# Seven-product pairs of feed-forward columns: product order 1 5 6 2 7 3 4, with shared sums grown in PSUM on copies made by ScalarE

## The chip, the core and the metric

One core of one Trainium2 chip runs one program. The metric is the device time of one execution, in microseconds (us). TensorE (PE in the profile) multiplies, VectorE (DVE), ScalarE (ACT) and GpSimd (POOL) do the element-wise work, and SyncE (SP) issues the loads of weights.

## What is computed

Two transformer blocks in sequence over 512 tokens of width 1024; the second block also carries 256 context tokens through most of its layers. What matters here is the feed-forward sublayer of the second block (inner width 2816):

```python
def swiglu(h, w1, w2):
    a, b = jnp.split(h @ w1, 2, axis=-1)
    return (jax.nn.silu(a) * b) @ w2

def ffn_sublayer(x, m, i, g, w1, w2):
    return x + HALF_STEP * m[:, 3 * i + 2, None] * swiglu(mod_norm(x, m, i, g), w1, w2)

x = ffn_sublayer(x, m, 0, norm_g[l, 0], ffn_w_in[l, 0], ffn_w_out[l, 0])
xc = ffn_sublayer(xc, mc, 0, norm_g[l, 0], ffn_w_in[l, 0], ffn_w_out[l, 0])
```

The rows `m` and `mc` come from a matrix-vector product (`silu(c) @ w_mod`) whose weights are read a row of 128 x 512 at a time.

## The kernel before

Every product is split into high and low halves for precision: three matmuls (high by high, high by low, low by high) stand for one. All engines run hand-ordered queues; each instruction waits on counting semaphores.

Four feed-forward sublayers lie in the second block. Three of them take tokens and context together as two halves of 384 columns; they are called a0, b0 and a1 here. Their 22 pairs of output columns (an a and a b block of 128) are worked off in six parts of 3, 4, 4, 4, 3 and 4 pairs (`parts_of`). The first part (`PLAIN`) uses ordinary products. In the other five parts, 19 pairs per sublayer and 57 in all, each pair is a group of seven products (`seven` in `tensor`, `scalar` and `vector`) instead of eight: a two by two block scheme in which some products multiply sums of weight blocks by sums of activation blocks. Each product is four inner steps of three matmuls with 384 columns. After each part comes the output projection of that part (`residual`), in four pairs of output blocks, each with four results: two for the tokens (X, 512 columns) and two for the context (C, 256 columns). VectorE adds these into X and C (L2566).

PSUM has eight banks. TensorE hands them out from a list, first in first out (`take`, `give`, L815). Before the change each of the seven products takes a bank of its own, and VectorE combines the products with seven additions (L3023): a1 = 1 + 2, u = 1 + 6, b1 = u + 5, u = u + 7, b2 = u + 5, b1 = b1 + 3, a2 = u + 4. ScalarE copies product 1 out of PSUM, takes Silu of a1 and a2 in SBUF, and writes the high halves of the gated products into Gh; VectorE multiplies (gates) and writes the low halves (L3032).

Weights come in chunks by SyncE into three raw slots (`sync`); a slot is free when VectorE has written the low halves that read it (`lo` of unit 2 for a group's first chunk, of unit 3 for its second), and for the first chunk when GpSimd has made the sum for product 4. GpSimd makes the sums of weight blocks for products 5, 6, 7 and 4 of the next group in that order (L3450, from rawb into SUMa), ScalarE makes high halves (`high_halves`, hib) and VectorE low halves (`low_halves`, lob, L2383), up to five products ahead of the one that TensorE is in.

Beside all this VectorE reduces rows of the modulation weights (L2409, MRa or MRb): three rows with each pair of an output projection (two in a part of three pairs), one row with each group of seven. Three row buffers go round. ScalarE issues the loads of rows (`mod_more`, L1660 to 1672), those that one step has used at the next step: in an output projection with each pair, in a group of seven at the fifth of its products (`pos == 4`).

## Time and profile before

| | us |
|---|---|
| median of 3 runs | 3347.58 (3343.74 to 3355.9) |
| the profiled execution, its own time | 3347.27 |
| its span from first to last instruction | 3345.5 |
| TensorE busy | 3238.1 (97%) |
| VectorE busy | 2444.6 (73%) |
| ScalarE busy | 1278.2 (38%) |
| GpSimd busy | 627.0 (19%) |
| granted clock of TensorE, mean | 0.987 |

A row of a timeline gives start, duration, engine, line, operation, output and inputs; "x2" is two in a row. A duration counts from issue, so of two back to back the second begins some 0.07 us before the first one's end. Behind a row stands in brackets how long the engine was idle before it, and what ended the wait. A group of the costliest instructions gives the busy time in total and the mean in ns.

### The profile page before, as it was taken

Reading aid. Unit: us, or ns where it says so; the run is one execution under the profiler, and the core shown is the slowest. Engines: PE = TensorE matmul, PEld = TensorE weight load, DVE = VectorE, ACT = ScalarE, POOL = GpSimd, SP = SyncE. Lnnn points to the kernel's source line nnn. Section 1 sums busy time; section 2 is a strip of 40 time slices with the busy share of each in tenths; the row PEclk is TensorE's granted clock in tenths of the full one; section 3 lists DMA queues with packets and bytes.
Section 4 is the critical chain, followed back from the end, with each engine's and each line's share of the span. In section 5 each row is a group of like instructions: output and inputs, shape, how many; then the busy total and the mean of one; then the engine's idle time right before and its main releaser. Section 6 shows DMA issues by size and latency. Waiting matters only on the chain. (4 is left out here: it accounts for less than half of the span.)

```text
span 3345.5 us, 45701 instructions
## 1 busy us (share of the span) xinstructions
PE 3238.1 (97%) x18042; PEld 2877.2 (86%) x18042; DVE 2444.6 (73%) x4483; ACT 1278.2 (38%) x2257; POOL 627.0 (19%) x657
## 2 busy tenths in 40 slices
PE   7989999999999999999999999999999999999998
PEld 6788778888999998877799999989999978788887
DVE  5576578888898898576788889888877865753333
ACT  4475543333332234345533333443333343533222
POOL 0100011112522221301052222143222213100000
PEclk9999999999999999999999999999999999999999
DMA  5201245554233333533213433322333243123332
GB/s 176 64 20 51 77 158 184 170 188 142 67 119 115 104 105 98 154 95 85 73 57 104 126 107 111 95 76 86 120 114 117 91 122 94 49 83 98 96 99 78
DMA packets 381928, 348.89 MB, mean 104 GB/s; under 512 B 17440, under 2 KB 338336, under 8 KB 381200
## 3 DMA queue, kind: packets, MB, share of 16 engines
q1 hardware_dynamic: 337696, 250.74, 24.8%
q0 software_dynamic: 17232, 46.84, 4.7%
q10 hardware_dynamic: 26784, 48.37, 4.5%
q8 instruction: 142, 2.33, 0.3%
q14 instruction: 74, 0.61, 0.1%
HBM read 339.60 MB, written 2.10 MB: 102 GB/s over the span
## 5 line engine op out<-in xcount | busy, mean ns | idle before, releaser
L824 PE MATMUL ps<-Hh,hib 128*128 128x512 f32 (+2 forms) x2672 | 955.9, 358 | 12.2 <-DVE Hl L2516 5.9
L824 PE MATMUL ps<-Hl,hib 128*128 128x512 f32 (+2 forms) x2672 | 946.0, 354 | 0.0
L824 PE MATMUL ps<-Hh,lob 128*128 128x512 f32 (+2 forms) x2672 | 945.7, 354 | 0.0
L1608 ACT ACTIVATE hib<-rawb 128x1024 fp32r<-128x1024 f32 (+2 forms) x589 | 508.9, 873 | 607.7 <-PE ps L824 606.8
L2381 DVE TENSOR_TENSOR lob<-rawb,hib 128x1024 fp32r<-128x1024 f32 (+2 forms) x361 | 441.4, 1226 | 383.7 <-ACT hib L1608 381.7
L824 PEld LDWEIGHTS ps<-Hh,hib 128*128 128x128 f32 x2672 | 507.8, 190 | 74.0 <-DVE Hl L2516 11.0
L824 PEld LDWEIGHTS ps<-Hh,lob 128*128 128x128 f32 x2672 | 507.6, 190 | 52.3
L824 PEld LDWEIGHTS ps<-Hl,hib 128*128 128x128 f32 x2672 | 508.3, 190 | 49.7 <-issue 1.0
L824 PE MATMUL ps<-Gha,hib 128*128 128x512 f32 (+1 forms) x704 | 238.0, 338 | 3.0 <-DVE lob L2381 1.9
L824 PE MATMUL ps<-Gla,hib 128*128 128x512 f32 (+1 forms) x704 | 237.3, 337 | 0.0
L824 PE MATMUL ps<-Gha,lob 128*128 128x512 f32 (+1 forms) x704 | 236.7, 336 | 0.0
L2383 DVE TENSOR_TENSOR lob<-rawb,hib 128x512 fp32r<-128x512 f32 x228 | 223.0, 988 | 11.1 <-ACT hib L1608 10.5
L3023 DVE TENSOR_TENSOR Tm<-Tm,ps 128x384 f32<-128x384 f32 x399 | 216.5, 548 | 17.7 <-PE ps L824 11.4
L824 PE MATMUL ps<-Ghb,hib 128*128 128x512 f32 (+1 forms) x528 | 187.5, 355 | 0.9 <-DVE lob L2381 0.6
L824 PE MATMUL ps<-Glb,hib 128*128 128x512 f32 (+1 forms) x528 | 187.1, 354 | 0.0
L824 PE MATMUL ps<-Ghb,lob 128*128 128x512 f32 (+1 forms) x528 | 186.8, 354 | 0.0
L2566 DVE SCALAR_TENSOR_TENSOR X<-ps,CF,X 128x512 f32<-128x512 f32 x176 | 125.0, 743 | 47.3 <-PE ps L824 47.3
L824 PE MATMUL ps<-Eha,hib 128*128 128x384 f32 x456 | 152.7, 335 | 3.7 <-DVE lob L2383 3.7
L824 PE MATMUL ps<-Ela,hib 128*128 128x384 f32 x456 | 152.3, 334 | 0.0
L824 PE MATMUL ps<-Eha,lob 128*128 128x384 f32 x456 | 152.3, 334 | 0.0
L824 PEld LDWEIGHTS ps<-Gha,hib 128*128 128x128 f32 x704 | 133.6, 190 | 19.1 <-DVE lob L2381 3.4
L824 PEld LDWEIGHTS ps<-Gha,lob 128*128 128x128 f32 x704 | 133.4, 190 | 14.2
(330 smaller groups left out, 5759.4 us busy)
## 6 DMA issues: line engine op xcount, KB each, us to landing
rawb<-in_ffn_w_in SPq DMA_DIRECT2D x114, 512.0 KB, 3.9
rawb<-in_ffn_w_out SPq DMA_DIRECT2D x76, 512.0 KB, 3.4
rawb<-in_w_in SPq DMA_DIRECT2D x74, 512.0 KB, 3.7
rawb<-in_w_ff SPq DMA_DIRECT2D x64, 512.0 KB, 3.8
rawb<-in_ffn_w_in SPq DMA_DIRECT2D x124, 256.0 KB, 3.3
MRa<-in_w_mod_t ACTq DMA_DIRECT2D x117, 256.0 KB, 3.3
MR<-in_w_mod_t POOLq DMA_DIRECT2D x112, 256.0 KB, 3.5
MRb<-in_w_mod_t ACTq DMA_DIRECT2D x59, 256.0 KB, 3.2
```

The lines of the kernel that those rows point to most:

```text
L824: return e.matmul(out, lhsT, rhs, start=start, stop=stop)
L1608: return e.activation(out, src, f, **k)
L2381: e.tensor_tensor(lob_of(x.chunk), raw_of(x.chunk), hib_of(x.chunk), ALU.subtract).then_inc(*done(("lo", x.u)))
L2383: e.tensor_tensor(by_q(half_of(lob, x)), weights_source(x.cross.name[0], x), by_q(half_of(hib, x)), ALU.subtract).then_inc(*done(("lo", x.u)))
L2566: m = e.scalar_tensor_tensor(o, y, cf, o, ALU.mult, ALU.add)
L3023: e.tensor_tensor(slot(to), a, b, op).then_inc(*done(*keys))
```

## The change

The seven products of a group go in the order 1 5 6 2 7 3 4 and share three banks, named a, e and b, all taken at the group's start. Product 1 goes into a. ScalarE copies a into b (`spread`). Product 6 is added by TensorE onto that copy in b; ScalarE copies that sum to SBUF as u (`copied`). Product 2 is added onto a, 7 onto b, 4 onto b, and 3 onto e, which holds product 5; ScalarE copies product 5 to SBUF first (`kept`, slot p5). ScalarE takes Silu straight from PSUM. VectorE is left with two additions: p5 + b after product 7 (`two`), and u + e after product 3. TensorE waits for the copy that must precede each product. Bank b must be one whose last use wrote at least 384 columns (`over=HALF`); a context result of 256 columns doesn't count. Product 1 waits until both a and b are free. VectorE's row reduction in a group (`mod_step(1)`) moves from the end of the fifth product's step to the third product's step; ScalarE's row loads stay at the fifth.

```diff
-ORDER = [1, 2, 6, 5, 7, 3, 4]
+ORDER = [1, 5, 6, 2, 7, 3, 4]
+BANK = {1: "a", 2: "a", 6: "b", 7: "b", 4: "b", 5: "e", 3: "e"}
...
-            def take(*key):
-                b, before = free.pop(0)
+            def take(*key, columns=0, over=0):
+
+                n = next(n for n, (b, _) in enumerate(free) if written[b] >= over)
+                b, before = free.pop(n)
+                written[b] = columns or over
...
             def seven(N, name):
 
+                b = {"a": take("o", name, "a", columns=HALF), "e": take("o", name, "e", columns=HALF),
+                     "b": take("o", name, "b", over=HALF)}
+                after = {6: ("spread", name), 7: ("copied", name), 2: ("spread", name), 3: ("kept", name), 4: ("two", name)}
                 for x in P[name].units:
-                    b, before = take("o", name, x.m)
+                    o = ps[:, b[BANK[x.m]][0], 0:HALF]
                     w.wait_ge(*at("lo", x.u))
-                    freed(before)
+                    if x.m == 1:
+                        freed(b["a"][1])
+                        freed(b["b"][1])
+                    elif x.m == 5:
+                        freed(b["e"][1])
+                    else:
+                        w.wait_ge(*at(*after[x.m]))
...
+                        e.matmul(o, wh, acts_sum(N, 0, x.m, q), start=x.m in (1, 5) and q == 0, stop=False, skip_group_check=True)
...
+                    if x.m in (2, 3, 4):
+                        give("o", name, BANK[x.m])
...
                     if x.m == 1:
+                        w.wait_ge(*at("full", name, 1))
+                        act(product("b"), product("a"), ACT.Copy).then_inc(*done(("spread", name)))
+                    elif x.m == 5:
+                        tmp("seven", name, "p5")
+                        w.wait_ge(*at("full", name, 5))
+                        act(slot("p5"), product("e"), ACT.Copy).then_inc(*done(("kept", name)))
+                    elif x.m == 6:
                         tmp("seven", name, "u")
-                        w.wait_ge(*at("full", name, 1))
...
-                        gate("a1")
+                        w.wait_ge(*at("full", name, 6))
+                        act(slot("u"), product("b"), ACT.Copy).then_inc(*done(("copied", name)))
+                    elif x.m == 2:
+                        gate("a1", "a", 2)
                     elif x.m == 4:
                         high("a1", 0)
-                        gate("a2")
+                        gate("a2", "b", 4)
...
-                    if m == 1:
+                    if m == 5:
+                        tmp("seven", name, "p5")
+                    elif m == 6:
                         tmp("seven", name, "u")
+                        mod_step(1)
                     elif m == 2:
...
+                    elif m == 7:
+                        w.wait_ge(*at("full", name, 7))
+                        w.wait_ge(*at("kept", name))
+                        add("p5", slot("p5"), product("b"), ("two", name))
+                    elif m == 3:
+                        w.wait_ge(*at("full", name, 3))
                         w.wait_ge(*at("copied", name))
-                        add("a1", slot("u"), product(2), ("free", "o", name, 2), ("whole", name, "a1"))
...
+                        add("u", slot("u"), product("e"), ("free", "o", name, "e"))
                         own()
...
-                    if pos == 4:
-                        mod_step(1)
```

VectorE's queue at the first group after an output projection (a0, third part), before the change, right behind the update of X and C by the projection's last pair: lob are low halves, Tm<-Tm,ps the additions, and "ISA MRa" is the group's row reduction, which waits for its row.

```order
L2383 TENSOR_TENSOR lob<-rawb,hib 128x512 [waits act] x2
L2383 TENSOR_TENSOR lob<-SUMa,hib 128x512 [waits act]
L3023 TENSOR_TENSOR Tm<-Tm,ps 128x384 [waits pe]
L2383 TENSOR_TENSOR lob<-rawb,hib 128x512 [waits act]
L3023 TENSOR_TENSOR Tm<-Tm,ps 128x384 [waits pe]
L2383 TENSOR_TENSOR lob<-rawb,hib 128x512 [waits act]
L3023 TENSOR_TENSOR Tm<-Tm,ps 128x384 [waits pe,dve]
L2383 TENSOR_TENSOR lob<-SUMa,hib 128x512 [waits act]
L3023 TENSOR_TENSOR Tm<-Tm,ps 128x384 [waits pe]
L3023 TENSOR_TENSOR Tm<-Tm,ps 128x384 [waits dve]
L2409 ISA MRa,M<-MRa 128x512 [waits row1]
```

The same queue of VectorE after the change, with that update of X and C at its head:

```order
L2595 SCALAR_TENSOR_TENSOR X<-ps,CF,X 128x512 [waits pe] x2
L2595 SCALAR_TENSOR_TENSOR C<-ps,CF,C 128x256 [waits pe] x2
L2412 TENSOR_TENSOR lob<-rawb,hib 128x512 [waits act] x2
L2412 TENSOR_TENSOR lob<-SUMa,hib 128x512 [waits act]
L2412 TENSOR_TENSOR lob<-rawb,hib 128x512 [waits act]
L2438 ISA MRa,M<-MRa 128x512 [waits row1]
L2438 ISA M 128x1
L2438 ISA MRa,M<-MRa 128x512
L2438 ISA M 128x1
L2412 TENSOR_TENSOR lob<-SUMa,hib 128x512 [waits act] x2
L3051 TENSOR_TENSOR Tm<-Tm,ps 128x384 [waits pe]
```

The row reduction now stands ahead of the group's first addition instead of behind five of them.

ScalarE's queue over the same group, before the change, up to the load of the next rows (DMA):

```order
L1608 ACTIVATE Tm<-ps 128x384 [waits pe]
L1608 ACTIVATE hib<-SUMa 128x512 [waits pool]
L1608 ACTIVATE hib<-rawb 128x512 [waits raw0,raw2,pe]
L1608 ACTIVATE Tm<-Tm 128x384 [waits dve]
L1608 ACTIVATE hib<-rawb 128x512 [waits pe]
L1608 ACTIVATE hib<-SUMa 128x512 [waits pool,pe]
L1672 DMA MRa<-in_w_mod_t 128x512 x3
```

And after the change, where ps<-ps is the copy from bank a into bank b:

```order
L1627 ACTIVATE ps<-ps 128x384 [waits pe]
L1627 ACTIVATE hib<-SUMa 128x512 [waits pool]
L1627 ACTIVATE Tm<-ps 128x384 [waits pe]
L1627 ACTIVATE hib<-rawb 128x512 [waits raw0,raw2]
L1627 ACTIVATE Tm<-ps 128x384 [waits pe]
L1627 ACTIVATE hib<-SUMa 128x512 [waits pool]
L1627 ACTIVATE Tm<-ps 128x384 [waits pe]
L1627 ACTIVATE hib<-SUMa 128x512 [waits pool]
L1691 DMA MRa<-in_w_mod_t 128x512 [waits dve] x3
```

The load of the rows has kept its place, behind the high halves for two groups' products and the group's fourth product.

ScalarE's queue in the projection ahead of it, before the change: the high halves of the coming group's first four products, in two pairs.

```order
L1608 ACTIVATE hib<-rawb 128x512 [waits raw1,raw0,pe]
L1608 ACTIVATE hib<-rawb 128x512
L1672 DMA MRa<-in_w_mod_t 128x512 [waits dve] x3
L1608 ACTIVATE hib<-SUMa 128x512 [waits pool,pe]
L1608 ACTIVATE hib<-SUMa 128x512
```

After the change the raw block of product 2 (the last row) comes with the second pair instead of the first, and so does its low half on VectorE, which frees a raw slot:

```order
L1627 ACTIVATE hib<-rawb 128x512 [waits raw1,raw0,pe]
L1627 ACTIVATE hib<-SUMa 128x512 [waits pool]
L1691 DMA MRa<-in_w_mod_t 128x512 [waits dve] x3
L1627 ACTIVATE hib<-SUMa 128x512 [waits pool,pe]
L1627 ACTIVATE hib<-rawb 128x512
```

The raw block that stood second of the four now stands last.

## Rows read from the trace of the kernel before

**Rows 1.** The page, busy time of each engine, share of the span, instructions

```profile
PE 3238.1 (97%) x18042; PEld 2877.2 (86%) x18042; DVE 2444.6 (73%) x4483; ACT 1278.2 (38%) x2257; POOL 627.0 (19%) x657
```

**Rows 2.** Stretches from first to last seven-product group: length, busy time, clock; a0, b0, a1

```profile
880.17:1289.80 409.63, 403.87 (x2320) 387.26 (x2319) 367.60 (x658) 133.21 (x240) 109.97 (x72) 1.00 0.35 104
1738.13:2145.70 407.57, 403.62 (x2320) 387.39 (x2319) 366.33 (x652) 134.07 (x241) 109.38 (x72) 1.00 0.35 106
2268.48:2670.65 402.17, 402.17 (x2320) 387.50 (x2319) 324.43 (x544) 136.21 (x241) 105.94 (x72) 1.00 0.35 107
```

**Rows 3.** Timeline of TensorE, a0's third part: first, second and fifth product

```profile
971.86 0.34 PE L824 MATMUL ps<-Hh,hib 128*128 128x384 f32 x1
...
973.95 0.33 PE L824 MATMUL ps<-Hh,hib 128*128 128x384 f32 x1
...
981.61 0.44 PE L824 MATMUL ps<-Eha,hib 128*128 128x384 f32 x1 [1.26 <-DVE lob L2383]
```

**Rows 4.** Timeline of VectorE around that part's start

```profile
956.78 0.69 DVE L2409 CUSTOM_DVE_ANT_0 MRa<-MRa 128x512 f32<-128x512 f32 x1 [1.06 <-DMA MRa<-in_w_mod_t]
...
957.40 1.77 DVE L2409 CUSTOM_DVE_ANT_0 MRa<-MRa 128x512 f32<-128x512 f32 x1
...
970.64 1.28 DVE L2383 TENSOR_TENSOR lob<-SUMa,hib 128x512 fp32r<-128x512 f32 x2
...
972.45 1.77 DVE L2409 CUSTOM_DVE_ANT_0 MRa<-MRa 128x512 f32<-128x512 f32 x1
...
978.78 1.40 DVE L2566 SCALAR_TENSOR_TENSOR X<-ps,CF,X 128x512 f32<-128x512 f32 x2
...
980.88 1.28 DVE L2383 TENSOR_TENSOR lob<-rawb,hib 128x512 fp32r<-128x512 f32 x2
```

**Rows 5.** Timeline of GpSimd, the sums for that part's first and second group

```profile
951.96 1.30 POOL L3450 TENSOR_TENSOR SUMa<-rawb 128x512 f32<-128x512 f32 x1 [29.66 <-DMA rawb<-in_ffn_w_in]
...
972.14 1.52 POOL L3450 TENSOR_TENSOR SUMa<-rawb 128x512 f32<-128x512 f32 x1 [13.53 <-DVE lob L2383]
```

**Rows 6.** Timeline of SyncE, the loads of the second chunk of those two groups

```profile
947.84 0.37 SPq L3512 DMA_DIRECT2D rawb<-in_ffn_w_in  x1
...
964.96 0.37 SPq L3512 DMA_DIRECT2D rawb<-in_ffn_w_in  x1
```

**Rows 7.** Timeline of VectorE, the last pair's update at other parts' starts

```profile
885.17 1.40 DVE L2566 SCALAR_TENSOR_TENSOR X<-ps,CF,X 128x512 f32<-128x512 f32 x2
...
1233.23 1.39 DVE L2566 SCALAR_TENSOR_TENSOR X<-ps,CF,X 128x512 f32<-128x512 f32 x2
...
2360.92 1.40 DVE L2566 SCALAR_TENSOR_TENSOR X<-ps,CF,X 128x512 f32<-128x512 f32 x2
```

**Rows 8.** Stretches of two parts, as in rows 2: a0's last, a1's third

```profile
1231.40:1289.80 58.40, 58.40 (x340) 58.40 (x339) 51.58 (x78) 23.66 (x43) 17.86 (x12) 1.00 0.24 73
2360.14:2451.80 91.66, 91.66 (x530) 87.76 (x529) 72.89 (x127) 29.71 (x52) 24.46 (x18) 1.00 0.37 115
```

**Rows 9.** Timeline of ScalarE's queue: loads of rows in the projection and the group

```profile
953.29 1.30 ACTq L1672 DMA_DIRECT2D MRa<-in_w_mod_t  x3
...
983.35 0.34 ACTq L1672 DMA_DIRECT2D MRa<-in_w_mod_t  x1
```

**Rows 10.** Groups of instructions in a0: busy us, mean ns, idle before

```profile
L1608 ACT ACTIVATE Tm<-ps 128x384 f32<-128x384 f32 x19 | 9.1, 477 | 3.7 <-PE ps L824 3.7
L3023 DVE TENSOR_TENSOR Tm<-Tm,ps 128x384 f32<-128x384 f32 x132 | 71.5, 547 | 2.1
```

**Rows 11.** Timeline of TensorE, two long idle times elsewhere in the program

```profile
1335.15 0.50 PE L824 MATMUL ps<-hib,Hh 128*128 128x512 f32 x1 [3.32 <-DVE lob L2381]
...
2835.25 0.39 PE L824 MATMUL ps<-near_maskr,identr 128*128 128x256 f32 x1 [3.03 <-ACT near_PTt L1608]
```

**Rows 12.** Stretches right behind those two idle times, columns as in rows 2

```profile
1335.70:1339.00 3.30, 3.30 (x9) 2.58 (x8) 2.96 (x3) 0.00 (x0) 1.57 (x3) 0.50 0.62 183
2835.25:2839.40 4.15, 4.15 (x25) 3.14 (x25) 3.92 (x14) 1.59 (x4) 0.00 (x0) 1.00 0.02 4
```

More of the change, by code:

```diff
@@ L809, in tensor @@
             free = [(b, None) for b in range(8)]
+            written = [0] * 8
             later = []
@@ L933, in gemm @@
                 s_ = P[name]
-                got = {o: take("o", name, o) for o in s_.outs}
+                got = {o: take("o", name, o, columns=columns_of(o)) for o in s_.outs}
                 last = s_.chunks[-1]
@@ L1037, in seam @@
             def seam(keys_, acts):
-                got = {key: {o: take("o", key, o) for o in P[key].outs} for key in keys_}
+                got = {key: {o: take("o", key, o, columns=columns_of(o)) for o in P[key].outs} for key in keys_}
                 for last in (False, True):
@@ L2120, in slot, with product, gate @@
                     return Tm[:, get("tmp", "seven", name, which)[0], 0:HALF]
-                def gate(which):
-                    w.wait_ge(*at("whole", name, which))
-                    act(slot(which), slot(which), ACT.Silu).then_inc(*done(("swsilu", name, which)))
+                def product(which):
+                    return ps[:, bank("o", name, which), 0:HALF]
+                def gate(which, bank_, m):
+                    tmp("seven", name, which)
+                    w.wait_ge(*at("full", name, m))
+                    act(slot(which), product(bank_), ACT.Silu).then_inc(*done(("free", "o", name, bank_), ("swsilu", name, which)))
                 def high(which, t):
@@ L2139, in seven @@
                     if x.m == 1:
-                        tmp("seven", name, "u")
-                        w.wait_ge(*at("full", name, 1))
-                        act(slot("u"), ps[:, bank("o", name, 1), 0:HALF], ACT.Copy).then_inc(
-                            *done(("free", "o", name, 1), ("copied", name)))
-                    elif x.m == 6:
-                        gate("a1")
+                        w.wait_ge(*at("full", name, 1))
[5 more added lines that the diff above has]
+                    elif x.m == 6:
+                        tmp("seven", name, "u")
+                        w.wait_ge(*at("full", name, 6))
+                        act(slot("u"), product("b"), ACT.Copy).then_inc(*done(("copied", name)))
+                    elif x.m == 2:
+                        gate("a1", "a", 2)
                     elif x.m == 4:
                         high("a1", 0)
-                        gate("a2")
+                        gate("a2", "b", 4)
                         left.append(lambda: high("a2", 1))
@@ L3016, in slot, with product @@
                     return Tm[:, get("tmp", "seven", name, which)[0], 0:HALF]
-                def product(m):
-                    w.wait_ge(*at("full", name, m))
-                    return ps[:, bank("o", name, m), 0:HALF]
+                def product(which):
+                    return ps[:, bank("o", name, which), 0:HALF]
                 def add(to, a, b, *keys, op=ALU.add):
@@ L3039, in seven @@
                     m = x.m
-                    if m == 1:
+                    if m == 5:
+                        tmp("seven", name, "p5")
+                    elif m == 6:
                         tmp("seven", name, "u")
+                        mod_step(1)
                     elif m == 2:
-                        tmp_mine("seven", name, "a1")
-                        w.wait_ge(*at("copied", name))
-                        add("a1", slot("u"), product(2), ("free", "o", name, 2), ("whole", name, "a1"))
-                    elif m == 6:
-                        add("u", slot("u"), product(6), ("free", "o", name, 6))
-                    elif m == 5:
-                        tmp_mine("seven", name, "b1")
-                        own()
-                        add("b1", slot("u"), product(5))
-                    elif m == 7:
-                        add("u", slot("u"), product(7), ("free", "o", name, 7))
-                        tmp_mine("seven", name, "b2")
-                        own()
-                        add("b2", slot("u"), product(5), ("free", "o", name, 5))
-                    elif m == 3:
-                        add("b1", slot("b1"), product(3), ("free", "o", name, 3))
-                        own()
-                        gated("a1", "b1")
-                    else:
@@ new lines, in seven @@
+                        tmp("seven", name, "a1")
+                    elif m == 7:
[4 more added lines that the diff above has]
+                        w.wait_ge(*at("full", name, 3))
+                        w.wait_ge(*at("copied", name))
+                        add("u", slot("u"), product("e"), ("free", "o", name, "e"))
+                        own()
+                        gated("a1", "u")
+                    elif m == 4:
@@ L3063, in seven @@
                         tmp("seven", name, "a2")
-                        add("a2", slot("u"), product(4), ("free", "o", name, 4), ("whole", name, "a2"))
                         low("a1", 0)
-                        left[:] = [lambda: gated("a2", "b2"), lambda: low("a2", 1, ("g", N, part, f))]
+                        left[:] = [lambda: gated("a2", "p5"), lambda: low("a2", 1, ("g", N, part, f))]
                         while last and left:
                             left.pop(0)()
-                    if pos == 4:
-                        mod_step(1)
```

8 lines of the change are left out of this document (4 added, 4 removed).

## The prediction

> **What bounds the kernel now.** First the page: TensorE is busy for 97% of the span and VectorE for 73% [rows 1]. Taking work from VectorE can therefore pay only where TensorE waits for it. Next the three sublayers that the change touches, each from its first to its last group of seven [rows 2]. They have the same matmuls to do. In a1 TensorE is busy through the whole 402.17 us; a0 takes 409.63 and b0 407.57. All that a faster VectorE could give back there is 7.46 + 5.40 = 12.9 us, 0.4% of the time. So the upside is small, and the question is what the new waits cost TensorE.
>
> The timeline shows what VectorE is late with. A product takes 973.95 - 971.86 = 2.09 us [rows 3], a group of seven 14.6. In the third part of a0 the fifth product stands still for 1.26 us, until 981.61, for a low half that VectorE starts only at 980.88 [rows 3, 4]. The reason lies ahead of it in VectorE's queue: the last pair's update of X, at 978.78, comes 6.9 us after TensorE has gone on to the new part at 971.86. Before that stand row reductions, and those that run beside GpSimd's sums take 1.77 instead of 0.69 us [rows 4, 5]. The update is late, and today nobody waits for it: the old scheme takes the banks of the last pair only for its fifth and later products.
>
> **The change, part by part.** *Additions.* Five of seven additions go, 57 x 5 x 0.547 = 156 us of VectorE's time [rows 10]. By rows 2 at most 12.9 of that shows. I take 10, because stalls as the one at 981.61 make up most of it and the longer wait below swallows them.
>
> *Copies in ScalarE.* Two more per group at about 0.48 us [rows 10]. The first must end within product 5, the next ones within a product likewise, 2.09 us. Ahead of the first, after product 1, stands the high half of the previous group's second result, which waits for VectorE's multiplication, and that for a low half and a Silu: about 0.4 + 0.6 + 0.6 + 0.5 + 0.4 us from the end of the group before, 2.6 with the waits, so the copy ends near 3.1 of the 4.2 us it has. Cover is 1 us. If a sum of GpSimd (1.3 to 1.5 us [rows 5]) falls in front of the multiplication, up to 0.45 us per group is left over, in at most 27 groups (those in the middle of a part): 0 to 12 us. I take 0, for GpSimd's sum and that multiplication come at nearly the same moment and either may be first. A copy into PSUM has no row; the copy out of it, 0.48 us, is the nearest, and the cover bears double that.
>
> *Bank b.* This is the first large term. At a part's start the list of free banks holds the eight results of the projection's last two pairs, oldest first: X, X, C, C of the third pair, then X, X, C, C of the fourth. Banks a and e are the third pair's X results. Bank b needs 384 written columns; the two C results have 256, so b becomes the fourth pair's first X result. Product 1 waits for it, at the very start of the part. This holds for all 15 parts with groups. Price: the update of X less the part's start. With the row of today it is 978.78 + 0.70 - 971.86 = 7.6 us [rows 3, 4]. But the order of products moves something ahead of it. Product 2's low half frees the raw slot for the next group's second chunk; it now stands in the second pair of halves (in the place of the sums at 970.64) instead of the first, and the load that stood at 964.96 goes out at about 971.9 [rows 4, 6]. From load to first sum it is 951.96 - 947.84 = 4.1 us [rows 5, 6]. So the sums that run from 972.14 today begin near 976, behind the reductions. Three of these at 1.77 (the first of them at 972.45) fall back to 0.69, and a fourth, at 957.40, as well, since VectorE is no longer late at the end of the part before and that sum is made earlier: 4 x 1.08 = 4.3 us. The wait is 7.6 - 4.3 = 3.3 us. It occurs in a0's and b0's third, fourth and fifth part: 6 x 3.3 = 20 us. In the second part of each sublayer the update starts 885.17 - 880.17 = 5.0 us behind, ends at 5.7 [rows 2, 7], and with one such price less costs 4.6: 3 x 4.6 = 14. In the sixth part of a0 it ends 2.5 us behind [rows 7, 8], in b0's somewhat less, and with freed reductions between 0 and that: 2 for both. In a1 the third part's is 1.5 us behind at 2360.92 [rows 7, 8], and less than that in the later ones; with two freed reductions ahead it is not late: 0. Sum 36 us; bounds 20 (the first six alone) and 68 (no contention gone).
>
> At this point a page bears on why b can't be just any bank. The Trainium skill, page "PSUM — Partial Sum Buffer", section "The four PSUM rules", says that ScalarE's writes leave the bits alone that decide whether a matmul adds or overwrites, so a matmul adds to such a copy only in columns that an earlier matmul wrote. No run here shows it. If any free bank would do, b would be a C result of the third pair, long since read: this term would be 0 and the sum 3374.
>
> *The moved row reduction.* This is the second. In a projection each pair uses three rows, and ScalarE loads the three that replace the previous pair's. After the last pair no row is under way: the next load stands at the first group's fifth step (at 983.35 today [rows 9]). Before, VectorE's reduction stood behind five additions, later than that. Now it stands at the third step, ahead of the additions, and everything behind it waits: two low halves, and the addition "two", for which product 4 waits. ScalarE gets to the load when product 2, the fourth, is done, at 4 x 2.09 + 0.2 = 8.6 us from the start of product 1. From load to reduction it is 956.78 - 953.29 = 3.5 us [rows 4, 9]: 12.1. Two reductions of 0.61, two low halves of 0.64 and the addition of 0.55 [rows 4, 10] end at 15.2. Product 4 is due at 6 x 2.09 = 12.5. Wait: 2.65 us, and 2.05 in a1, where a row needs one reduction. It occurs behind every projection that uses three rows with its last pair, that is at three parts of each sublayer: 6 x 2.65 + 3 x 2.05 = 22 us. Bounds: 0 (a row still under way) and 30.
>
> *Clock.* After an idle 3.32 us the clock stood at 0.50, its lower level of 1.2 GHz, for the next 3.3 us; after 3.03 us elsewhere it stayed at 1.00 [rows 11, 12]. 3.3 us at half clock lose 1.65. I take that for the nine waits of 3.3 and 4.6 us and not for the nine shorter ones: 15 us; bounds 0 and 30. The Trainium skill, "TensorE: Matmul & The Clock Gate", section "Why this matters for your kernels", asks for short idle gaps because a longer one puts the clock back to its half. The trace agrees at 1335 and not at 2835. By the rule the 15 us stay in, by the second row they go and the sum is 3395.
>
> *Sum.* Against the profiled execution's own 3347.3 us (the median is 3347.6, so nothing is to be shifted): 3347.3 - 10 + 36 + 22 + 15 = **3410 us**, 1.9% slower.
>
> **Rivals.** *Only the bank wait*: a row is under way at the third step. Then 22 us fall away: 3388. For it: bounds of that term. Against: rows 9 and the order of ScalarE's queue, where no load stands between. *Contention stays*: the reductions keep their 1.77. Then each of six waits costs 4.3 more: 3436. It needs the raw slot to be freed early, against the order of the high halves. *A stall in each group*: the first copy ends late by 0.45 us, 27 to 57 times: 3422 to 3436. *Faster*: VectorE's relief comes through and the banks are free in time; this decides if the last pair's update ends before the part begins, as for a1's late parts. TensorE would run a0 and b0 as it runs a1: 3347.3 - 12.9 = 3334. Against: the update hangs on row loads and reductions of the projection, which the change leaves as they are, not on the group's additions. *No change*: small waits and the relief cancel, 3340 to 3355.
>
> **How the numbers follow.** Forecast with both waits 0.70; only the bank wait 0.13; contention or a stall in each group 0.08; no change 0.05; faster 0.04. The range goes from the bank wait alone without a loss of clock (3388 - 15, rounded down for shorter waits, 3368) to 3440, the dearer rivals. A measurement of this kernel tells about 0.5% from no change, 17 us: faster 0.04, same 0.05, slower 0.91.
>
> **What would show it.** In the changed kernel's profile the first matmul of 128x384 behind each projection must stand behind an idle time of 3 to 5 us put down to VectorE's X update, in a0 and b0 more than in a1; reductions before it at 0.69 instead of 1.77 would prove the shift of GpSimd's sums. In the first group of a part the seventh product must show 2 to 3 us put down to the addition, and VectorE a wait for a row's load. The clock should show short stretches at 0.50 there. Within later groups TensorE should run without a gap. Wrong would be the forecast if product 1 starts at once, if the reduction finds its row, or if gaps come in every group.

## The result, and the profile after

The changed kernel takes 3403.69 us (median of 4 runs, 3402.95 to 3406.23) against 3348.43 us (4 runs, 3343.74 to 3355.9) for the kernel before: a ratio of 1.0164, 95% interval 1.0145 to 1.0184. It is 1.6% slower; 3410 us were forecast. Its profiled execution has a span of 3402.0 us, 56.5 more than before.

The page, busy time of each engine (compare [rows 1]): VectorE has lost 150 us of work, and TensorE, with the same 18042 instructions, has become 20 us busier, mostly because it runs at half clock (1.2 instead of 2.4 GHz) in places.

```profile
PE 3258.2 (96%) x18042; PEld 2892.5 (85%) x18042; DVE 2294.4 (67%) x4198; ACT 1334.4 (39%) x2371; POOL 609.7 (18%) x657
```

The three sublayers from first to last group, in the columns of [rows 2] (stretch, length, busy time of PE, PEld, DVE, ACT and POOL, granted clock, DMA):

```profile
886.84:1313.71 426.87, 410.92 (x2318) 393.41 (x2319) 310.58 (x558) 151.89 (x276) 102.42 (x72) 0.98 0.33 100
1765.90:2191.14 425.24, 410.76 (x2318) 393.41 (x2319) 307.91 (x552) 151.89 (x276) 102.13 (x72) 0.99 0.33 101
2317.32:2727.02 409.70, 405.97 (x2318) 388.84 (x2319) 279.72 (x444) 151.77 (x276) 103.28 (x72) 1.00 0.34 105
```

They are 17.2, 17.7 and 7.5 us longer than before, 42.4 together. These stretches begin with product 1's first matmul and so leave out the wait ahead of it; three such waits of 4.5 us make 13.5 more. That is 55.9 of the 56.5.

What TensorE waits for over the three sublayers, and the mixers that lie between a0 and b0 (us in total, times, longest us):

```profile
PE ps L1412 <- DVE X L2595: 30.9, 10, 4.3
PE ps L1412 <- DVE Tm L3051: 13.0, 9, 1.9
...
PE ps L1412 <- ACT ps L1627: 3.3, 13, 1.3
```

L1412 is the first of the three matmuls of an inner step in the groups of seven. Before, those matmuls waited only for low halves. Now there are three kinds of wait: for the last pair's X update (product 1), for the addition "two" (product 4, the seventh) and for ScalarE's copy of bank a into b (product 6, the third). The idle time is counted from the modelled end of the matmul before; from start to start each wait costs 0.16 us more, so 32.5, 14.4 and 5.4 us.

One place shows the first two, the start of a0's third part (compare [rows 3]). Timeline of TensorE:

```profile
984.35 0.66 PE L1412 MATMUL ps<-Hh,hib 128*128 128x384 f32 x1 [3.15 <-DVE X L2595]
984.81 0.53 PE L1413 MATMUL ps<-Hl,hib 128*128 128x384 f32 x1
985.13 0.53 PE L1414 MATMUL ps<-Hh,lob 128*128 128x384 f32 x1
...
1001.32 0.41 PE L1412 MATMUL ps<-Hh,hib 128*128 128x384 f32 x1 [1.57 <-DVE Tm L3051]
```

Timeline of VectorE there (compare [rows 4]): the projection's last two reductions, the X update that frees bank b, the reduction of the group's row, and the low halves and the addition "two" behind it.

```profile
982.23 0.69 DVE L2438 CUSTOM_DVE_ANT_0 MRa<-MRa 128x512 f32<-128x512 f32 x1
...
982.84 0.69 DVE L2438 CUSTOM_DVE_ANT_0 MRa<-MRa 128x512 f32<-128x512 f32 x1
...
983.46 1.41 DVE L2595 SCALAR_TENSOR_TENSOR X<-ps,CF,X 128x512 f32<-128x512 f32 x2
...
998.19 0.69 DVE L2438 CUSTOM_DVE_ANT_0 MRa<-MRa 128x512 f32<-128x512 f32 x1 [4.99 <-DMA MRa<-in_w_mod_t]
...
999.42 1.29 DVE L2412 TENSOR_TENSOR lob<-SUMa,hib 128x512 fp32r<-128x512 f32 x2
1000.63 0.55 DVE L3051 TENSOR_TENSOR Tm<-Tm,ps 128x384 f32<-128x384 f32 x1
```

No reduction takes 1.77 us here any more, because GpSimd's first sum for the second group now begins at 983.97, when the reductions are over; before, it began 0.3 us behind the part's start [rows 5]:

```profile
983.97 1.28 POOL L3470 TENSOR_TENSOR SUMa<-rawb 128x512 f32<-128x512 f32 x1 [22.73 <-DMA rawb<-in_ffn_w_in]
```

### The profile page after: what moved, and what is told of

The parts are those of the page before. It is cut to its first block, busy times and chain, and to the rows that moved or that the text cites. A ratio compares the mean times of both kernels' runs of the same rounds, so it can differ in the third digit from the quotient of the medians.

```text
span 3402.0 us, 45485 instructions
## 1 busy us (share of the span) xinstructions
PE 3258.2 (96%) x18042; PEld 2892.5 (85%) x18042; DVE 2294.4 (67%) x4198; ACT 1334.4 (39%) x2371; POOL 609.7 (18%) x657
## 4 chain that ended last, share of the span: by engine, by line
PE 76%; DVE 15%; ACT 5%; issue 2%; DMA 2%; POOL 0%; DVEq 0%; SPq 0%; ACTq 0%; POOLq 0%
PE ps L833 52%; PE ps L1412 8%; PE ps L1413 7%; PE ps L1414 7%; ACT hib L1627 2%; DVE lob L2410 2%; DVE X L2595 1%; DVE lob L2412 1%; PE ps L836 1%; DVE Tm L2534 1%; DVE MRa L2438 1%; ACT Tm L1627 1%; ACT Hh L1627 1%; DVE Tm L3051 1%; DMA MRa<-in_w_mod_t 1%
## 5 line engine op out<-in xcount | busy, mean ns | idle before, releaser
L833 PE MATMUL ps<-Hh,hib 128*128 128x512 f32 (+1 forms) x1760 | 652.6, 371 | 12.3 <-DVE Hl L2545 6.1
L833 PE MATMUL ps<-Hl,hib 128*128 128x512 f32 (+1 forms) x1760 | 642.7, 365 | 0.0
L833 PE MATMUL ps<-Hh,lob 128*128 128x512 f32 (+1 forms) x1760 | 642.4, 365 | 0.0
L833 PEld LDWEIGHTS ps<-Hl,hib 128*128 128x128 f32 x1760 | 337.9, 192 | 50.2 <-issue 1.0
L1412 PE MATMUL ps<-Hh,hib 128*128 128x384 f32 x912 | 310.8, 341 | 43.8 <-DVE X L2595 30.9
L1413 PE MATMUL ps<-Hl,hib 128*128 128x384 f32 x912 | 309.4, 339 | 0.0
L1414 PE MATMUL ps<-Hh,lob 128*128 128x384 f32 x912 | 309.2, 339 | 0.0
L1627 ACT ACTIVATE Tm<-ps 128x384 f32<-128x384 f32 (+2 forms) x312 | 159.4, 511 | 232.7 <-PE ps L1414 176.3
L1412 PEld LDWEIGHTS ps<-Hh,hib 128*128 128x128 f32 x912 | 174.2, 191 | 48.2 <-DVE X L2595 32.6
```

Of the source, the lines that this page charges most:

```text
L833: return e.matmul(out, lhsT, rhs, start=start, stop=stop)
L1412: e.matmul(o, wh, acts_sum(N, 0, x.m, q), start=x.m in (1, 5) and q == 0, stop=False, skip_group_check=True)
L1413: e.matmul(o, wh, acts_sum(N, 1, x.m, q), start=False, stop=False, skip_group_check=True)
L1414: m = e.matmul(o, wl, acts_sum(N, 0, x.m, q), start=False, stop=q == 3, skip_group_check=True)
L1627: return e.activation(out, src, f, **k)
```

## Experiments

Each kernel is the changed one, or the one before, with the edit shown. Their medians are compared with runs of the kernel before beside them, 3348.95 to 3349.39 us. Line numbers shift by a few from kernel to kernel.

### The three waits, taken away one at a time

**Bank b first.** At a part's start b, a and e are then the third pair's two X results and its first C result.

```diff
-                b = {"a": take("o", name, "a", columns=HALF), "e": take("o", name, "e", columns=HALF),
-                     "b": take("o", name, "b", over=HALF)}
+                b = {"b": take("o", name, "b", over=HALF)}
+                b["a"] = take("o", name, "a", columns=HALF)
+                b["e"] = take("o", name, "e", columns=HALF)
```

> The changed kernel with one edit: bank b is taken from the free list ahead of a and e, so that at a part's start b, a and e are the third pair's two X results and its first C result, all read long before. Theory (product 1 waits for the last pair's X update because that pair holds the first bank of 384 columns left): in the changed kernel's trace TensorE stands 32.5 us in eleven such waits, and matmuls at half clock behind the longer of them cost another 12; both go, 3404 - 45 = 3359 us. The other waits stay: 14.4 us at the seventh product of nine groups, 5.4 us at the third product of thirteen. Rival (the late X update is only met first at product 1; VectorE is late anyway, and the same time comes back at the first group's third or fifth product, where a low half is due that VectorE makes only after the update): of the 32.5 us some 15 to 20 come back as waits for low halves, 3375 to 3385 us.

Measured: 3387.46 us, ratio 1.011 (1.0095 to 1.0126), 16 us less than the changed kernel. (The expectation says eleven waits; the trace has ten.) The cause named was right, for the wait at product 1 is gone; its worth was not. TensorE's waits in the groups of seven:

```profile
PE ps L1413 <- DVE Tm L3052: 29.4, 12, 3.4
...
PE ps L1413 <- ACT ps L1628: 2.5, 15, 0.2
```

The waits at the seventh product have grown from 13.0 to 29.4 us and from nine to twelve. The rival had nearly the right amount to come back, but looked for it at the low halves of the third or fifth product. Two things make the seventh product's wait longer. In the three second parts, where the row had been there in time, VectorE is late because of the X update and what stands behind it, low halves and the row's reductions, some of them beside GpSimd's sums (two low halves at 886.62 take 3.33 us where two take 1.29 in the listing above): 2.3 to 2.8 us of wait, where none was. In a0's and b0's third to fifth parts the row comes later. Timelines of SyncE, ScalarE's queue and VectorE at a0's third part, which starts at 976.12 here:

```profile
983.90 0.37 SPq L3533 DMA_DIRECT2D rawb<-in_ffn_w_in  x1
...
984.66 0.82 ACTq L1692 DMA_DIRECT2D MRa<-in_w_mod_t  x2
...
988.48 0.69 DVE L2439 CUSTOM_DVE_ANT_0 MRa<-MRa 128x512 f32<-128x512 f32 x1 [3.40 <-DMA MRa<-in_w_mod_t]
```

The row's load goes out 0.76 us behind a load of weights and lands 3.8 us later. In the changed kernel TensorE's wait had put 6.7 us between the two, and the row took 2.6 us:

```profile
988.93 0.37 SPq L3532 DMA_DIRECT2D rawb<-in_ffn_w_in  x1
...
995.63 0.82 ACTq L1691 DMA_DIRECT2D MRa<-in_w_mod_t  x2
```

So the first wait hid part of the second.

**The row reduction back behind the fifth product.**

```diff
                     elif m == 6:
                         tmp("seven", name, "u")
-                        mod_step(1)
...
+                    if pos == 4:
+                        mod_step(1)
```

> The changed kernel with one edit: VectorE's row reduction of a group stands again behind the fifth product's step, where it stood before the change, behind the addition for which product 4 waits. Theory (that addition is late because the reduction ahead of it waits for a row which ScalarE loads only at its fifth step): the nine waits at the seventh product, 14.4 us in the changed kernel's trace, go to 0, with perhaps 1 us of half clock behind the longest; 3404 - 15 = 3389 us. The waits at product 1, 32.5 us, stay within 3 us. Rival (the addition is late because VectorE as a whole is late at a part's start, row or no row): the seventh product keeps over 1 us in most of the nine groups, 3395 to 3404 us.

Measured: 3384.18 us, ratio 1.0103 (1.0086 to 1.0119), 19.5 us less than the changed kernel. No wait for the addition is left; the waits for X stay. The waits for the copy fall too, though nothing of them was edited:

```profile
PE ps L1412 <- DVE X L2595: 30.3, 10, 4.3
...
PE ps L1412 <- ACT ps L1627: 1.2, 7, 0.2
```

14.4 us for the nine waits and 3 for the copy (5.4 to 2.4, from start to start) leave about 2. The slower matmul behind each of these fifteen waits, 0.08 to 0.11 us, makes up most of that. The rival (VectorE late, row or no row) is out as long as the wait at product 1 stands in front.

**The row loaded earlier instead.** The reduction stays at the third product; ScalarE issues the loads at its second step.

```diff
-                    if pos == 4 and mod["turn"] is not None:
+                    if pos == 1 and mod["turn"] is not None:
                         mod_more()
```

> The changed kernel with one edit on the other engine: ScalarE issues a group's row loads at its second step instead of its fifth; VectorE's reduction stays at the third step. Theory (the wait at the seventh product is the time of the load, not the place of the reduction): the load goes out some 6 us earlier in the group, about 2.5 us after product 1 starts, the row is there at 5.1, VectorE has reduced it at 6.3, long before product 7 is done at 10.4; the nine waits of together 14.4 us go, 3404 - 15 = 3389 us, the same as with the reduction moved back. Rival (two reductions ahead of the low halves and of the addition are too much work there): waits of 1.2 us stay at the seventh or appear at the fifth product, 3395 to 3400 us.

Measured: 3392.56 us, ratio 1.0129 (1.0113 to 1.0146). Again no wait at the seventh product: it was the load's time, not the reduction's place. But it saves 11 us and not 15, because the waits for the copy have doubled:

```profile
PE ps L1412 <- ACT ps L1627: 5.5, 26, 1.3
```

**The copy of a into b ahead of the high half.** How such a wait comes about shows in the changed kernel's second group (timelines of GpSimd, VectorE, ScalarE and TensorE):

```profile
904.46 1.69 POOL L3470 TENSOR_TENSOR SUMa<-rawb 128x512 f32<-128x512 f32 x1 [9.90 <-DMA rawb<-in_ffn_w_in]
904.92 1.65 DVE L3051 TENSOR_TENSOR Tm<-Tm 128x384 f32<-128x384 f32 x1
...
906.60 0.53 ACT L1627 ACTIVATE Gha<-Tm 128x384 fp32r<-128x384 f32 x1 [2.32 <-DVE Tm L3051]
907.03 0.47 ACT L1627 ACTIVATE ps<-ps 128x384 f32<-128x384 f32 x1
...
907.56 0.44 PE L1412 MATMUL ps<-Eha,hib 128*128 128x384 f32 x1 [0.17 <-ACT ps L1627]
```

The previous group's multiplication, 0.55 us by itself, starts 0.46 us behind a sum of GpSimd and takes 1.65. ScalarE's high half waits for it, the copy stands behind that, and TensorE loses 0.33 us, and 0.10 on the next matmul.

```diff
-                    if left:
+                    if left and x.m != 1:
                         left.pop(0)()
...
                         act(product("b"), product("a"), ACT.Copy).then_inc(*done(("spread", name)))
+                        if left:
+                            left.pop(0)()
```

> The changed kernel with one edit in ScalarE's queue: the copy of bank a into b stands ahead of the high half of the previous group's second result instead of behind it. Theory (thirteen groups stand still 0.33 us, and 0.1 on the next matmul, at their third product, one of them 1.45, because that high half waits for VectorE's multiplication, which takes 1.65 instead of 0.55 us where it starts beside a sum of GpSimd): these waits go, 5.4 + 1.4 = 7 us, 3404 - 7 = 3397 us; no wait for the copy is left. Rival (the copy is late by itself, by ScalarE's high halves or by the time of a copy into PSUM): the waits stay at about 0.3 us, 3402 to 3405 us. A second rival: the high half, put later, delays the low half behind it and so VectorE's next work; new waits for low halves would show in ordinary groups, 3400 to 3410 us.

Measured: 3398.2 us, ratio 1.0141 (1.0124 to 1.0158), 5.5 us less than the changed kernel, with no wait for the copy and none in its place. Theory confirmed.

### What the kernel before does with one part of the change

**The order of products alone**, with seven banks and seven additions.

```diff
-ORDER = [1, 2, 6, 5, 7, 3, 4]
+ORDER = [1, 5, 6, 2, 7, 3, 4]
...
-                    elif x.m == 6:
+                    elif x.m == 7:
                         gate("a1")
...
                         add("a1", slot("u"), product(2), ("free", "o", name, 2), ("whole", name, "a1"))
-                    elif m == 6:
                         add("u", slot("u"), product(6), ("free", "o", name, 6))
-                    elif m == 5:
                         tmp_mine("seven", name, "b1")
```

> The kernel before with the new order of products alone, 1 5 6 2 7 3 4: seven banks, seven additions on VectorE and its row reduction behind the fifth product, as before; the addition for product 2 and the two that followed products 6 and 5 stand behind product 2 now. Theory (the order alone shifts GpSimd's sums away from VectorE's row reductions, since the low half that frees the raw slot for the second chunk comes a pair later): no reduction of 1.77 us is left between the last two updates of X in the six projections of a0 and b0 that had three; the last pair's X update ends 2.4 to 3.1 us behind the part's start instead of 7.5 to 7.8; the waits of 1.3 us at the fifth product go, with the 4 us by which the projections of a0 and b0 were longer than those of a1: 3348 - 12 = 3336 us. Rival (the additions that went are what relieved VectorE): the update stays 7.5 us late, waits at the fifth product as before, 3345 to 3352 us.

Measured: 3347.5 us, ratio 0.9997 (0.9988 to 1.0006). The mechanism is confirmed, its size only in part. Around a0's third part, which starts at 975.37, GpSimd's sum comes behind the reductions, and the update ends 4.5 us behind the start instead of 7.6 (4.3 to 4.8 in the six parts, where 2.4 to 3.1 were expected):

```profile
978.51 0.68 DVE L2409 CUSTOM_DVE_ANT_0 MRa<-MRa 128x512 f32<-128x512 f32 x1
...
979.12 1.40 DVE L2566 SCALAR_TENSOR_TENSOR X<-ps,CF,X 128x512 f32<-128x512 f32 x2
...
979.59 1.30 POOL L3450 TENSOR_TENSOR SUMa<-rawb 128x512 f32<-128x512 f32 x1 [17.35 <-DMA rawb<-in_ffn_w_in]
```

Three reductions are short again. A fourth, at 961.01 at the end of the part before, still runs beside a sum and takes 1.77 us; in the changed kernel it takes 0.69, and VectorE has been idle there for 5.71 us before 961.06. So that one needs the additions to go as well.

The gain expected from it is refuted. The waits at the fifth product are gone, but VectorE is then late for low halves in the parts' later groups. The seven additions are the likely cause, since the changed kernel with the same order has no such wait, but no run takes them out alone. The three sublayers take 407.73, 406.08 and 402.11 us, 3.5 less than before in all:

```profile
882.12:1289.85 407.73, 403.52 (x2317) 387.04 (x2316) 363.35 (x654) 134.46 (x240) 108.72 (x72) 1.00 0.34 105
1739.94:2146.02 406.08, 403.24 (x2318) 387.08 (x2316) 364.94 (x652) 135.27 (x241) 108.56 (x72) 1.00 0.35 107
2268.63:2670.74 402.11, 402.07 (x2317) 387.12 (x2316) 325.69 (x544) 137.03 (x241) 104.03 (x72) 1.00 0.36 108
```

**The wait for bank b alone**, in the old order.

```diff
                     freed(before)
+                    if x.m == 1:
+                        freed(free[3][1])
```

> The kernel before with one wait more: product 1 of a group also waits until the fourth bank behind its own in the free list is free, which at a part's start is the last pair's first X result. Order of products, seven banks and additions as before. Theory (a wait for that bank costs the time by which the X update is late, and in the old order that is more than in the new): by the trace of before the update ends 5.7 us behind the start in each sublayer's second part, 7.5 to 7.8 in the six parts of a0 and b0, 0 to 2.6 in the other six, together 63 us; 8 us of waits at the fifth product go, some 15 us of half clock come: 3348 + 63 - 8 + 15 = 3418 us. Rival (the new order has no part in it, the wait costs the 32 us that it cost in the changed kernel): 3348 + 32 - 8 + 12 = 3384 us.

Measured: 3422.88 us, ratio 1.022 (1.0205 to 1.0236). The wait costs twice what it costs in the changed kernel, as the theory has it:

```profile
PE ps L824 <- DVE X L2568: 59.8, 13, 7.0
```

and the reductions ahead of the update still run beside GpSimd's sums (VectorE, a0's third part):

```profile
979.18 1.77 DVE L2411 CUSTOM_DVE_ANT_0 MRa<-MRa 128x512 f32<-128x512 f32 x1
...
980.88 1.74 DVE L2411 CUSTOM_DVE_ANT_0 MRa<-MRa 128x512 f32<-128x512 f32 x1
```

**The moved row reduction alone.**

```diff
                     elif m == 6:
+                        mod_step(1)
                         add("u", slot("u"), product(6), ("free", "o", name, 6))
...
-                    if pos == 4:
-                        mod_step(1)
```

> The kernel before with VectorE's row reduction moved to the third product's step, ahead of the addition for product 6; all else as before, ScalarE's row load at its fifth step too. Theory (the reduction waits for the row as in the changed kernel, about 4 us behind every projection that used three rows with its last pair, but in the old scheme no product of the same group waits for an addition, and the banks that the late additions free are wanted a group later): within 0.2% of before, 3342 to 3355 us, with VectorE idle in front of the reduction. Rival (a reduction that waits ahead of low halves and additions costs whatever the scheme): 14 us as in the changed kernel, 3362 us.

Measured: 3361.73 us, ratio 1.0037 (1.0023 to 1.005). The theory falls and the rival holds: it costs 12 us here as well. Only the way differs from the changed kernel, for TensorE never waits for an addition. VectorE waits for the row, in a0's third part for 2.87 us:

```profile
989.71 0.69 DVE L2409 CUSTOM_DVE_ANT_0 MRa<-MRa 128x512 f32<-128x512 f32 x1 [2.87 <-DMA MRa<-in_w_mod_t]
```

In the third to fifth parts of a0 and b0 TensorE then waits for low halves, mostly in the second and third groups, long after the row that was late. The waits in a0's third to fifth parts (the kernel before has three of together 3.7 us there):

```profile
PE ps L824 <- DVE lob L2383: 5.1, 9, 0.9
```

Whether VectorE falls behind by its wait for the row or by the reduction's own work, no run of this kernel tells. In the changed kernel, with fewer additions, it was the load alone: loaded early, the reduction costs nothing in the same place.

### All three waits away

> The changed kernel with three edits together: bank b taken ahead of a and e, the row reduction back behind the fifth product's step, the copy of a into b ahead of the previous group's high half. One at a time they took 16, 20 and 5 us off, together 41 of the 55; but with bank b alone the waits at the seventh product had grown from 14 to 31 us. Theory (the waits overlap: what one of them hides the next one shows, and only without all three does TensorE run through): TensorE waits less than 3 us in the three sublayers, no half clock there, 3404 - 68 + 2 = 3338 us, 10 us below before, what VectorE's relief was to bring. Rival (additive): 3404 - 41 = 3363 us, with waits left at the seventh product.

Measured: 3340.65 us (11 runs), ratio 0.9974 (0.9965 to 0.9983): 63 us less than the changed kernel, where the single savings come to 41, and 0.26% faster than the kernel before. The theory of overlapping waits holds, though 4.6 us of waits are left where less than 3 were expected. The sublayers take what a1 took before, within 1.6 us:

```profile
880.93:1284.67 403.74, 402.16 (x2317) 387.09 (x2316) 316.92 (x564) 152.42 (x279) 103.89 (x72) 1.00 0.35 107
1729.86:2133.58 403.72, 402.10 (x2317) 387.14 (x2316) 315.60 (x558) 152.22 (x279) 104.00 (x72) 1.00 0.35 108
2256.08:2659.57 403.49, 402.11 (x2317) 387.17 (x2316) 285.17 (x450) 153.18 (x279) 105.24 (x72) 1.00 0.35 108
```

What is left stands at the seventh product in the three second parts (TensorE's waits; then VectorE in a0's, two low halves ahead of "two"):

```profile
PE ps L1413 <- DVE Tm L3054: 4.6, 3, 1.6
```

```profile
892.18 2.37 DVE L2415 TENSOR_TENSOR lob<-SUMa,hib 128x512 fp32r<-128x512 f32 x2
894.48 0.54 DVE L3054 TENSOR_TENSOR Tm<-Tm,ps 128x384 f32<-128x384 f32 x1
```

**Two of the three**, the bank and the reduction:

> The changed kernel with two of the three edits: bank b taken ahead of a and e, and the row reduction back behind the fifth product's step; ScalarE's copy of a into b stays behind the previous group's high half. Theory (the two waits at a part's start hide one another: bank b alone took 16 us off and the reduction alone 20, but together they take what stands in the trace for both, 32.5 + 14.4 and the half clock behind them, 12, less 5 that stay at the seventh product of the three second parts): 3404 - 54 = 3350 us; against the kernel with all three edits, 3341, the difference of 7 to 9 us is the waits for the copy. Rival (the savings add): 3404 - 36 = 3368 us.

Measured: 3345.09 us, ratio 0.999 (0.9981 to 1.0). Alone they saved 16 and 19.5 us, together 58.6: the two waits do hide one another. TensorE's waits in the groups of seven:

```profile
PE ps L1413 <- DVE Tm L3052: 4.9, 3, 1.7
...
PE ps L1413 <- ACT ps L1628: 2.8, 8, 1.0
```

The waits for the copy fit the 4.4 us by which 3340.65 is lower; the intervals of the two kernels touch, so the medians alone don't settle that step.

**And the addition ahead of the low halves**, on top of the three edits:

```diff
                 for pos, x in enumerate(P[name].units):
+                    if x.m == 7:
+                        w.wait_ge(*at("full", name, 7))
+                        w.wait_ge(*at("kept", name))
+                        add("p5", slot("p5"), product("b"), ("two", name))
                     low_halves(reach(u=x.u))
...
-                    elif m == 7:
-                        w.wait_ge(*at("full", name, 7))
-                        w.wait_ge(*at("kept", name))
-                        add("p5", slot("p5"), product("b"), ("two", name))
```

> The kernel with all three edits and one more: VectorE does the addition for which product 4 waits ahead of that step's low halves instead of behind them. In the trace of the three edits TensorE's only waits in the groups of seven are three of 1.6 to 1.8 us at the seventh product of the first group of a0, b0 and a1, where two low halves of together 2.37 us stand ahead of the addition. Theory: those 5 us go, the three sublayers run without a wait, 3341 - 5 = 3336 us, 0.4% below before. Rival (VectorE then stands still for product 7 in every group, and low halves that used to be made in that time come late): waits for low halves in ordinary groups, 3341 to 3360 us.

Measured: 3337.68 us (5 runs), ratio 0.9963 (0.995 to 0.9975). The waits shrink but do not go, and no others come in the groups of seven:

```profile
PE ps L1413 <- DVE Tm L3054: 2.7, 3, 0.9
```

This is the fastest version. Its interval overlaps that of the three edits, so the last step by itself isn't settled; that this version beats the kernel before is.

**Any bank as b.**

```diff
-                     "b": take("o", name, "b", over=HALF)}
+                     "b": take("o", name, "b", columns=HALF)}
```

> The changed kernel with the demand on bank b dropped: b is simply the bank that stands first in the list, at a part's start the third pair's first C result, of which only 256 columns were written in its last use; so in the first group of each part the sums in columns 256 to 383 need not hold the copy of product 1 that ScalarE put there, and the output may be wrong by that. It prices the rule on banks: theory (as with b taken first: the wait at product 1 goes and half of it comes back at the seventh product) 3380 to 3392 us, not the 3374 that would be the sum without the term for bank b; rival (the terms add) 3404 - 45 = 3359 us.

Measured, in one run: 3387.24 us, as with bank b taken first (3387.46). Without the demand the change would still have cost 38 us, not the 27 that the prediction's sum gave for this case (3374; even that sum keeps the 15 us of clock, which were priced on the very waits that fall away, so by its own terms it should have been 3359).

## Why the prediction was right, and where its terms were off

The forecast, 3410, is 6 us above the result, and both waits of its sum stood where they were put. That it is so near, 63 us against 56 in the trace, is partly luck: the reduction was taken 7.6 us too dear, and the copies, taken at nothing, cost 6.8. By term, from start to start:

| term | predicted | measured in the changed kernel | how the second comes out |
|---|---|---|---|
| VectorE's relief | -10 | -12 | six waits at the fifth product, 8.1, and 4.0 in the projections beside them, gone |
| bank b | +36 | +32.5 | 30.9 + 10 x 0.16 |
| moved row reduction | +22 | +14.4 | 13.0 + 9 x 0.16 |
| half clock | +15 | +13 | 87 matmuls with 0.15 us more each |
| copies | 0 (0 to 12) | +6.8 | 3.3 + 13 x 0.16, and 13 x 0.11 on the next matmul |

The remaining 1.5 us are about 0.08 us on the second matmul behind each of the nineteen other waits.

*Relief.* Right. The kernel with the three edits shows its worth: 8.7 us off the median, against 12.9 at most. The order alone gives 3.5 of it in the trace, too little for its medians to show; the rest came only in a kernel without the additions.

*Bank b.* Right in place and mechanism. The update is due with reductions at 0.69 us, as worked out from the shift of the sums, and both halves of that were tried: in the old order the same wait costs 62 us from start to start, and the order alone takes 3.1 us off the update, three of the four reductions that the prediction counted. The fourth went for the reason given, VectorE being no longer late at the end of the part before. In a0's third to fifth parts it came to 3.1 to 3.7 us (3.3 predicted), in the second parts to 4.3 (4.6). In b0's third to fifth it was 2.4 to 2.5, and the sixth parts had 0.7 and 0 where 1 each was taken.

*Moved row reduction.* The mechanism was right and the size wrong. The step that failed is "From load to reduction it is 956.78 - 953.29 = 3.5 us", read from a projection [rows 4, 9]. In the group it was 2.5 to 2.9 us, nine times over, so the waits were 0.9 to 1.9 us where 2.05 and 2.65 were worked out. In the projection a load of weights had gone out 2.5 us behind the row's, at 955.75; the kernel with bank b first shows 3.8 to 4.4 us where one is under way in the group too. That this is the cause was seen in eighteen loads of the two kernels, but not tried by itself.

*Clock.* Right in sum, not in place. Six waits at product 1 and one at the seventh were followed by half clock, 1.9 us each on average where nine at 1.65 were taken, so that the sum came out near is luck. The first 5.87 us of two parts of a0, behind waits of 3.15 and 3.10 us (matmuls in them, and the granted clock behind POOL's count):

```profile
984.35:990.22 5.87, 5.87 (x18) 5.87 (x19) 5.16 (x6) 1.01 (x2) 3.78 (x3) 0.50 0.02 5
1083.84:1089.71 5.87, 5.87 (x34) 5.87 (x35) 5.51 (x7) 2.03 (x4) 4.42 (x4) 1.00 0.01 3
```

*Copies.* The wrong choice between the bounds. The case "GpSimd's sum falls in front of the multiplication", 0.45 us in up to 27 groups, was described and priced, and then taken at 0. It occurs in 13 groups at 0.44 us (one of them at 1.6), and in 26 when the row's load goes out earlier. The Trainium skill, page "SBUF — State Buffer", section "Who interferes with whom", bears on it: an addition or multiplication with both inputs in SBUF contends with GpSimd's reads. The trace agrees: 0.55 us becomes 1.65, while the X update, with one input in PSUM, keeps its 1.41 for two beside a sum (983.46 and 983.97 above).

*The rivals.* "Only the bank wait" lacked its condition, since no row was under way. Its price was sound: without the wait for the row the kernel takes 3384.18 or 3392.56 us, against the rival's 3388. What misled was the opposite subtraction, the sum without the bank term: taken away alone, the first wait is worth 16 us and not 45, because the second one grows behind it. "Contention stays" can be seen in the kernel with the wait alone, in the old order. "Faster" needed the three edits that the change does not have.

## What to carry to other kernels

A resource that is taken early in a fixed order brings the wait of its last user with it: before a scheme needs fewer buffers but all at once, look up for each boundary which buffer comes next and who still holds it. Waits in a row on one engine do not add up: price each with the others gone as well, or fix them together, for here three edits worth 41 us one by one were worth 63 together. And work taken off an engine that isn't the bound pays only where its lateness was seen (12 us here, out of 150 us of work); a new dependence on that same engine costs wherever it is late.

## What the runs showed of the hardware

- The length of an idle time did not decide whether the clock fell. After 2.39 us at 1863.79 the first matmuls ran at half clock (the granted clock over the first 5.91 us is 0.71); after 3.10 at 1083.84 and 2.50 at 1963.88 they did not. Why, no run shows. A matmul of 384 columns came every 0.32 us at 1.2 GHz and every 0.173 at 2.4.

```profile
1863.79 0.48 PE L1412 MATMUL ps<-Hh,hib 128*128 128x384 f32 x1 [2.39 <-DVE X L2595]
1864.07 0.52 PE L1413 MATMUL ps<-Hl,hib 128*128 128x384 f32 x1
...
1963.88 0.41 PE L1412 MATMUL ps<-Hh,hib 128*128 128x384 f32 x1 [2.50 <-DVE X L2595]
```

- From a row's load (128 x 512) to its reduction it was 2.5 to 2.9 us in the twelve cases where SyncE's last load of weights lay 4 us or more back, and 3.8 to 4.4 us in the six where it lay 0.7 to 1.6 us back.
- ScalarE copies 128 x 384 from one PSUM bank to another in 0.47 us, the time of its copy from PSUM to SBUF.
- A matmul does not add to what ScalarE has written in every bank. With any bank as b, the output lies 0.33 (relative) off the reference's. This is in line with the rule of the Trainium skill, page "PSUM — Partial Sum Buffer", section "The four PSUM rules", that the prediction draws on. Which columns are off was not read out.
